# PSUM banks and waits of the down projection's second half in a two-block fp32 kernel

## The edit

For the second half (`hf` = 1) the map of banks gives every product a bank of its own, 0 to 5, and product 4 one bank for each of its two results, 6 and 7; before, products 1 and 6, 7 and 5, 2 and 3 shared banks 1, 2 and 3, and product 4 had 4 and 5. The first half is left in banks 4 to 7, as before. PE signals `out_tile` after products 1, 6, 7, 2 and 3 and after the first result of product 4 of the last chunk, and DVE waits for each product before adding it. PE's wait for the first half's adds (`x_done`) stands ahead of product 2 of the second half's first chunk, where it stood ahead of product 4. The arithmetic and the order of the adds are the same.

```diff
 BANK_OF = [{1: (4, 4), 6: (4, 4), 7: (5, 5), 5: (5, 5), 2: (6, 6), 3: (6, 6), 4: (7, 7)},
-           {1: (1, 1), 6: (1, 1), 7: (2, 2), 5: (2, 2), 2: (3, 3), 3: (3, 3), 4: (4, 5)}]
-SECOND_IN_BANK = (6, 5, 3)
+           {1: (0, 0), 6: (1, 1), 7: (2, 2), 5: (3, 3), 2: (4, 4), 3: (5, 5), 4: (6, 7)}]
+SECOND_IN_BANK = ((6, 5, 3), ())
...
-                                if tail and (n, m) in ((2, 1), (3, 1), (4, 0)):
+                                if tail and n != 5 and m == (n != 4):
                                     last.then_inc(s["out_tile"], 1)
...
                         product(5, SX[0], T1).then_inc(s["sum_used"], 1)
+                        if hf and k == 0:
+                            pe.wait_ge(s["x_done"], 8 * (6 + 2 * l) + 4)
                         product(2, a12, b21)
                         pe.wait_ge(s["weights_summed"], 4 * i + 4)
                         product(3, SX[2], b22)
-                        if hf and k == 0:
-                            pe.wait_ge(s["x_done"], 8 * (6 + 2 * l) + 4)
                         done(product(4, a22, T4))
...
+                def formed(n):
+                    if hf:
+                        V.wait_ge(s["out_tile"], 9 * (1 + l) + n)
+
+                if hf == 0:
+                    multiplied(c)
+                formed(1)
+                for f in range(4):
+                    part(1, f, 2)
+                formed(2)
+                for f in range(4):
+                    part(6, f, 1 if f < 2 else 2)
+                formed(3)
+                for f in (2, 3):
+                    part(7, f, 2)
                 if hf:
                     V.wait_ge(s["sum_used"], 6 * l + 6)
-                else:
-                    multiplied(c)
-                for f in range(4):
-                    part(1, f, 2)
-                for f in range(4):
-                    part(6, f, 1 if f < 2 else 2)
-                for f in (2, 3):
-                    part(7, f, 2)
                 for f in range(4):
                     part(5, f, 1)
-
-                if hf:
-                    V.wait_ge(s["out_tile"], 3 * (3 + 2 * l) + 2)
+                formed(4)
                 for f in range(2):
                     part(2, f, 0)
+                formed(5)
                 for f in range(2):
                     add(3, f, 1).then_inc(s["x_done"], 1)
...
-                if hf:
-                    V.wait_ge(s["out_tile"], 3 * (3 + 2 * l) + 3)
+                formed(6)
                 add(4, 2, 0).then_inc(s["x_done"], 1)
```

More of the change, by code:

```diff
@@ L219, in of_product @@
             b = BANK_OF[hf][n][m]
-            a = 512 * (b % 2) + S * (n in SECOND_IN_BANK) + TH * m
+            a = 512 * (b % 2) + S * (n in SECOND_IN_BANK[hf]) + TH * m
             return pair[b // 2][:, a:a + TH]
@@ L1101, in product @@
                                 o = of_product(hf, n, m)
-                                opens = k == 0 and n not in SECOND_IN_BANK and BANK_OF[hf][n].index(BANK_OF[hf][n][m]) == m
+                                opens = k == 0 and n not in SECOND_IN_BANK[hf] and BANK_OF[hf][n].index(BANK_OF[hf][n][m]) == m
                                 for t in range(n_p):
@@ L2282, in _ @@
                 V.tensor_tensor(AR[:, 1024 * hf:1024 * hf + 1024], CM, (PC, PD)[hf], ALU.mult).then_inc(s["scz_ready"], 1)
-            folded_residual(XL, then_apart, 1, 1, 16, tiles_of(ck("sco", 0), ck("sco", 1), 4), 8, HL)
+            folded_residual(XL, then_apart, 1, 1, 16, tiles_of(ck("sco", 0), ck("sco", 1), 5), 8, HL)
             ffn(1, 8, XL, HL, S)
```

## The program it belongs to

```python
def conv_ffn(a, w_up, conv_w, w_down):
    g, u = jnp.split(dwconv3(a @ w_up, conv_w), 2, axis=-1)
    return (jax.nn.silu(g) * u) @ w_down

def second_block(...):
    for i in range(DEPTH):
        ...
        h = h + g1 * y_lat
        h = h + g2 * conv_ffn(modulate(rms_norm(h, norm_ffn[i]), sh2, sc2), ffn_w_up[i], ffn_conv[i], ffn_w_down[i])
        ...
    return h
```

## Where the time went without the edit

| what | value |
|---|---|
| median of 3 runs | 1985.34 us (1977.81 to 1986.54) |
| the profiled execution | 1986.11 us |
| its span in the profile | 1984.3 us |
| granted TensorE clock, mean share of full speed | 0.974 |
| PE busy | 1875.4 us, 95% of the span |
| DVE busy | 909.3 us, 46% |
| ACT busy | 371.8 us, 19% |
| chain that ended last: PE / DVE / ACT | 87% / 8% / 2% |
| DVE adds of line 2186 | x80, 340 to 485 ns each |

### Its profile

The page is one execution under the profiler, slowest core; times in us unless marked ns, Lnnn a source line. Parts: engine busy times, 40 slices in busy tenths (PEclk is TensorE's granted clock), DMA queues, the critical chain, the costliest instruction groups (busy, mean ns, idle before and its releaser), DMA issues.

```text
span 1984.3 us, 45659 instructions
## 1 busy us (share of the span) xinstructions
PE 1875.4 (95%) x20976; PEld 1639.5 (83%) x20976; DVE 909.3 (46%) x1566; ACT 371.8 (19%) x691; POOL 25.1 (1%) x24
## 2 busy tenths in 40 slices
PE   6999987989998999997999998999999989999998
PEld 4788776889997688785989997667888988878898
DVE  3868786100004758765100004575667661134355
ACT  3012232100002022232100003163211101021110
POOL 0000200000000000200000000000000000000000
PEclk8999998999999999998999999999999999999999
DMA  9994547699995673543799994211878553435330
GB/s 359 387 386 157 192 167 282 234 361 404 423 413 202 220 261 129 204 178 133 300 388 410 423 405 149 85 43 43 283 270 296 199 206 119 136 127 170 122 113 23
DMA packets 180613, 466.33 MB, mean 235 GB/s; under 512 B 5152, under 2 KB 55680, under 8 KB 172288
## 3 DMA queue, kind: packets, MB, share of 16 engines
q1 hardware_dynamic: 180192, 463.83, 62.9%
q10 hardware_dynamic: 288, 0.52, 0.1%
HBM read 463.29 MB, written 1.05 MB: 234 GB/s over the span
## 4 chain that ended last, share of the span: by engine, by line
PE 87%; DVE 8%; ACT 2%; issue 1%; DMA 1%; SPq 0%; DVEq 0%; ACTq 0%
PE pair L395 86%; DVE AR L1557 1%; DMA ring<-in_ada_w 1%; PE pair L1034 1%; DVE RST L1612 1%; DVE AR L1795 1%; DVE XH L2186 1%; ACT AR L1279 1%; DVE XH L1557 1%; DVE AR L1805 0%; SPq L286 0%; PE pair L903 0%; DVE AR L1809 0%; DVE XH L1796 0%; DVE AR L1787 0%
## 5 line engine op out<-in xcount | busy, mean ns | idle before, releaser
L395 PE MATMUL pair<-XH,ring 128*128 128x256 f32 (+1 forms) x3328 | 751.4, 387 | 19.2 <-ACT XH L1180 17.3
L395 PEld LDWEIGHTS pair<-XH,ring 128*128 128x128 f32 (+1 forms) x3328 | 629.6, 191 | 126.0 <-issue 30.4
L395 PE MATMUL pair<-AR,ring 128*64 128x88 f32 (+2 forms) x14336 | 700.5, 249 | 19.0 <-issue 14.9
L395 PEld LDWEIGHTS pair<-AR,ring 128*64 128x64 f32 (+1 forms) x14336 | 670.8, 140 | 42.6 <-issue 22.9
L2044 DVE TENSOR_TENSOR AR<-AR,pair 128x352 f32<-128x352 f32 x32 | 16.7, 521 | 428.9 <-PE pair L395 428.9
L1557 DVE SCALAR_TENSOR_TENSOR AR<-ring,CACT,AR 128x512 f32<-128x512 f32 x245 | 184.2, 752 | 8.7
L395 PE MATMUL pair<-AR 128*64 128x128 f32 (+5 forms) x1472 | 145.4, 302 | 6.2 <-ACT AR L1446 3.3
L395 PEld LDWEIGHTS pair<-AR 128*64 128x64 f32 (+3 forms) x1472 | 116.2, 152 | 17.9 <-issue 4.2
L2242 DVE SCALAR_TENSOR_TENSOR AR<-pair,VEC,AR 128x255 f32<-128x255 f32 x88 | 41.9, 476 | 96.2 <-ACT AR L1471 96.2
L1379 ACT ACTIVATE AR<-pair 128x704 f32 (+1 forms) x32 | 24.4, 762 | 306.1 <-PE pair L395 306.1
L1471 ACT ACTIVATE AR<-pair,VEC 128x256 f32<-128x256 f32 x88 | 36.6, 467 | 217.9 <-PE pair L395 217.9
(11 more groups left out here) (268 smaller groups left out, 1199.9 us busy)
## 6 DMA issues: line engine op xcount, KB each, us to landing
ring<-in_ada_w SPq DMA_DIRECT2D x48, 2048.0 KB, 13.1
ring<-in_w_gate SPq DMA_DIRECT2D x32, 2048.0 KB, 10.4
ring<-in_w_up SPq DMA_DIRECT2D x32, 2048.0 KB, 10.6
ring<-in_w_down SPq DMA_DIRECT2D x32, 2048.0 KB, 11.3
ring<-in_ffn_w_up SPq DMA_DIRECT2D x44, 1024.0 KB, 7.6
ring<-in_w_in SPq DMA_DIRECT2D x18, 2048.0 KB, 14.4
ring<-in_ffn_w_down SPq DMA_DIRECT2D x8, 2048.0 KB, 8.0
ring<-in_sc_w_in SPq DMA_DIRECT2D x6, 2048.0 KB, 7.9
```

Source lines behind the costliest of these rows:

```text
L395: return pe.matmul(o, lhsT, rhs, start=start, stop=stop, **kw)
```

## On the chip

New time over old: 0.9971, so close to no change.

| | before | after |
|---|---|---|
| median, 11 runs each | 1979.15 us (1977.06 to 1986.54) | 1976.87 us (1970.93 to 1978.91) |
| the profiled execution | 1986.11 us, span 1984.3 | 1975.87 us, span 1974.1 |
| mean granted TensorE clock in it | 0.974 | 0.978 |
| PE / DVE / ACT busy | 1875.4 / 909.3 / 371.8 us | 1868.5 / 910.0 / 371.5 us |

The ratio after to before is 0.9971, 95% interval 0.9959 to 0.9983: faster by 0.29%, which is 5.7 us of 1979.15 (3.4 to 8.1). The runs scatter, so other summaries of them give other sizes: the two medians are 2.3 us apart, the means (1980.53 and 1975.72) 4.8. The direction is clear; of the size the interval says how well it is known.

What follows compares the result with a forecast made beforehand. TensorE was taken to bound the down projection, except in each layer's tail, where VectorE still adds. Tails of 2.1 and 2.6 us, with the store up to 5 us off 1985, gave 1980.5 us, 8 in 10 between 1974.5 and 1986.

Steps and rivals of the forecast that it cites:

- Layer 1's tail: End of layer 1: VectorE's adds ended 2.45 us after TensorE; only a last add of about 0.35 would remain, about 2.1 us off.
- The forecast that VectorE keeps up with the products: Layer 1's tail: a product takes 1.48 us, its two to four adds 0.6 to 1.3 us at 0.32 each.
- The store: End of layer 1: the result's stores move forward with the adds, the larger gaining more, for a few tenths of a us extra.
- Layer 0's tail: End of layer 0: squares start near 1626.5 and the sums near 1628.85 instead of 1631.47, about 2.6 us off.
- The cost of the moved wait: Second half, ahead of product 2: first half's adds end 0.3 us before its first weights load, so no stall.
- The sum: Both tails together: 2.1 + 2.6 = 4.7 us, with the store up to 5 us of 1985, 0.25%.
- the verdict drawn from the sum: Whole kernel: the gain is less than the spread of the runs; chance 0.89 for a time within 0.5%.
- The rival: Both layers, before product 2: adds a product (1.75 us) late, TensorE stalls, near 1988 us; slower overall was given 0.03.

## Looking back

### Why the prediction was right about the tails and wrong about their worth

**The main cause.** The gain comes from adding products to the residual while TensorE still multiplies. Before, VectorE stood until product 5 of the last chunk was done, and then needed 6.33 us for 20 adds, of which 2.45 lay behind TensorE's last product; after, the last add ends 0.39 us behind it. In both layers together the two tails are 6.11 us shorter, and the repeated runs give 5.7 (3.4 to 8.1). With the adds held back as before but in the new banks the kernel took 1.0006 times the time of before (0.9990 to 1.0022), with the same 2.45 us; with the old, shared banks but adds as soon as both products of a bank were done, the last add ended 0.40 us behind the last product, and TensorE's wait in layer 0 was 2.01 us instead of 4.07 (with the new banks 1.49). So the start of the adds is what shortens the tails, and the banks are what allows the finest grain of it. In time that kernel was at 0.9987 of before (0.9973 to 1.0000), which does not settle how much of the 5.7 us it keeps: its tails were 4.68 us shorter, but in its one trace 1.8 us were lost between them, where the clock stood at its half level for longer. Why the banks matter the Trainium skill says, in "PSUM — Partial Sum Buffer", section "PSUM bank collisions raise a hardware error": TensorE writing and VectorE reading the same bank and the same quadrant of partitions at once is an error. No run here shows that, as none lets the two meet in a bank; that they don't disturb each other in different banks agrees with the traces, in which one add took 340 to 485 ns in the kernel before and 339 to 484 in the kernel after, where more of them ran beside products.

**Layer 1's tail, forecast 2.1 us.** Right: 2.45 - 0.39 = 2.06 us. The forecast that VectorE keeps up with the products held, if not product by product. It had priced an add at 0.32 us and a product at 1.48; products follow each other every 1.31 us, and the ten adds of the first three, most of them 128x256, took 3.74 us (0.37 each) without a wait. They were done just before the fourth product was, and VectorE waits for each of the later ones for 0.2 to 0.7 us.

**The store, forecast "a few tenths".** Right, 0.54 us. The first store (640 KB) is now issued 1.3 us ahead of the second instead of 0.8, and the stretch from the last add to the end is 3.60 us instead of 4.14; with both stores held until the last add it was 4.88, 0.4 us of it because the second was then issued later.

**Layer 0's tail, forecast 2.6 us.** The wait was sized rightly (4.06 to 1.49, 2.57 us), but this term of the sum was too small: it stopped at the start of the sums of squares. The stretch from the last product to the next stage shrank from 9.67 to 6.16 us, by 3.51, since the four sums took 1.13 us instead of 2.08. In its 4 us of idleness TensorE's granted clock fell from full to half (0.86 over the gap, 0.50 in the sums), and in the 1.5 us of after it did not (1.00). In the kernel before with this gap filled with spare matmuls, the sums still started 4.07 us after the last product but took 1.13 us. That 0.95 us is the missing part. The 2.08 us of the sums stood in the profile before, and the forecast took nothing off it. By the Trainium skill ("TensorE: Matmul & The Clock Gate", Part 1) the clock goes between two states, half when TensorE is idle and full when it is busy; the 0.50 and 1.00 of these stretches agree.

**The cost of the moved wait, forecast none.** TensorE now waits for the first half's adds ahead of product 2 of the second half, where it waited ahead of product 4. Right, with 0.33 us to spare: in layer 1 those adds end at 1942.86, product 2 loads at 1943.19, 1.74 us after product 5's loads, as before, and in layer 0 the margin is the same.

**The sum.** The forecast was 4.7 to 5 us off. The traces give 3.51 + 2.60 = 6.11, and the comparison of 11 runs with 11 gave a ratio of 0.9971 (0.9959 to 0.9983), 5.7 us. Three steps of the forecast failed. The first is layer 0's term, 2.6 us where 3.51 were measured, because the clock was left out. The second is the verdict drawn from the sum: a gain "less than the spread of the runs" was taken for one that leaves the time the same. A spread of 8 to 9 us in single runs doesn't hide a shift of 5 us from repeated runs: the interval here was 0.12% to either side, and the kernel is faster clear of it, though within the half per cent that was given a chance of 0.89. The third is the start of the sum: 4.7 to 5 us were taken off 1985.34, the median of three runs, and eleven runs of the kernel before have their median at 1979.15. So the forecast time, 1980.5 us, lies above that median of the kernel before, and 3.6 us above the 1976.87 measured. As a share of its own start the forecast is 0.24% and the measured gain 0.29%, which are near each other. The rival, TensorE stalled ahead of product 2 and a time near 1988 us, did not come.

**What isn't the change.** Of the 10.2 us between the two profiled spans 4.07 lie ahead of layer 0's last product, where both kernels do the same work. The same 18520 matmuls kept TensorE busy 6.0 us longer in the execution of before (1538.22 us against 1532.20), at a mean granted clock of 0.97 against 0.98. That this is no gift of the change shows in the kernel before with spare matmuls in layer 0's gap, whose program up to there is that of before: it was there at 1622.97 us, the kernel before at 1627.41, the kernel after at 1623.34.

### What to carry to other kernels

Where one engine drains what another accumulates, look at the last product of a stage: the drain of the earlier ones can be done by then if a wait is set for each (or for each bank), and what is left is one add. When a gap of the matmul engine shrinks, price also what runs right behind it: it may have run at the lower clock. Read how far the lower clock reaches into the next stage too, as that differed from trace to trace here. A gain of a few microseconds is judged against the interval of repeated runs, not against their spread, and is taken off a median of enough of them; two single profiled spans may differ by more than the change for reasons that lie elsewhere, so cut them at common points and compare stretch by stretch.

### What the runs showed of the hardware

The clock in layer 0's gap, over five traces: TensorE idle for 4.06 to 4.07 us, the sums at 0.50 of the clock, 2.08 us (before, and the new banks with the adds held back); idle for 2.01 us, the clock fell in the midst of the sums, 1.50 us (shared banks, adds after each pair of products); idle for 1.49 us (after) or 0.42 us (gap filled), the sums at full clock, 1.13 us. The stage that follows after another 3.54 us of idleness began at the lower clock in the kernel after as well (0.54 over its first 2 us), so shortening the first gap did not save that start. The lower clock reached 3.5 us into this stage in before and in after, 2.9 with the new banks and the adds held back, and 5.8 in the kernel with shared banks and early adds.

Two stores at the very end overlap. The larger one (640 KB) landed 3.3 to 3.4 us after its issue in every trace, the smaller one (384 KB) 3.1, 3.7 or 4.0 us after its own, with 1.3, 0.8 or 0.4 us of head start for the larger.
